# One stage from the first load to the end of the first GEMM: first job tile by tile with its norm, heads normed in place between the weight splits

**Trace summary.** The page is one execution under the profiler, slowest core; times in us unless marked ns, Lnnn a source line. Parts: engine busy times, 40 slices in busy tenths (PEclk is TensorE's granted clock), DMA queues, the critical chain, the costliest instruction groups (busy, mean ns, idle before and its releaser), DMA issues. The chain is left out here.

```text
span 2915.4 us, 34931 instructions
## 1 busy us (share of the span) xinstructions
PE 2578.4 (88%) x12876; PEld 2122.8 (73%) x12876; DVE 1455.9 (50%) x3337; ACT 1023.1 (35%) x2273; POOL 218.3 (7%) x236
## 2 busy tenths in 40 slices
PE   2999984699994668998898999888699999999998
PEld 2888884587894566887666888766587887888877
DVE  3121137675778876512984653168764213233235
ACT  3112125154466443312884223144443213122132
POOL 1000002000002002200220000144000000000000
PEclk9999987589898898999999999999899999999999
DMA  2112130000000005310002124100341111111113
GB/s 92 47 48 79 43 99 0 1 1 1 1 1 1 1 3 196 84 48 15 21 23 64 48 63 150 69 1 1 138 171 52 47 57 45 51 47 47 50 46 147
DMA packets 105083, 153.08 MB, mean 53 GB/s; under 512 B 35409, under 2 KB 49873, under 8 KB 104913
## 3 DMA queue, kind: packets, MB, share of 16 engines
q1 hardware_dynamic: 96464, 125.67, 14.0%
q0 software_dynamic: 3840, 12.59, 1.1%
q10 hardware_dynamic: 4608, 12.58, 1.1%
HBM read 121.44 MB, written 29.36 MB: 52 GB/s over the span
## 5 line engine op out<-in xcount | busy, mean ns | idle before, releaser
L1326 PE MATMUL banks<-mhT,mmwhi 128*128 128x512 f32 x1024 | 316.3, 390 | 3.9 <-ACT qsq L3002 2.8
L1317 PE MATMUL banks<-mmwhi,fT 128*128 128x512 f32 x1024 | 315.9, 390 | 3.7 <-ACT qsq L3002 3.7
L381 PE MATMUL banks<-g1whi,hT 128*128 128x512 f32 (+1 forms) x1024 | 302.0, 379 | 5.7 <-DVE g1wlo L347 5.7
L1301 DVE TENSOR_TENSOR mmwlo<-mmwraw,mmwhi 128x512 fp32r<-128x512 f32 x144 | 97.2, 689 | 369.3 <-ACT mmwhi L1296 369.3
L1296 ACT ACTIVATE mmwhi<-mmwraw 128x512 fp32r<-128x512 f32 x144 | 89.1, 629 | 412.8 <-DMA mmwraw<-in_w_down 207.0
L1326 PEld LDWEIGHTS banks<-mhT,mmwhi 128*128 128x128 f32 x1024 | 191.6, 188 | 45.6 <-ACT qsq L3002 4.5
L1317 PEld LDWEIGHTS banks<-mmwhi,fT 128*128 128x128 f32 x1024 | 191.8, 188 | 45.1 <-ACT qsq L3002 5.4
L381 PEld LDWEIGHTS banks<-g1whi,hT 128*128 128x128 f32 x1024 | 189.5, 189 | 41.0 <-DVE g1wlo L347 5.9
L1326 PE MATMUL banks<-mhT,mmwlo 128*128 128x512 f32 x512 | 199.4, 389 | 0.0
L1317 PE MATMUL banks<-mmwlo,fT 128*128 128x512 f32 x512 | 199.4, 389 | 0.0
L381 PE MATMUL banks<-g1wlo,hT 128*128 128x512 f32 (+1 forms) x512 | 193.8, 379 | 0.0
(11 more groups left out here) (443 smaller groups left out, 5509.9 us busy)
## 6 DMA issues: line engine op xcount, KB each, us to landing
mmwraw<-in_w_up SPq DMA_DIRECT2D x64, 256.0 KB, 2.7
mmwraw<-in_w_down SPq DMA_DIRECT2D x64, 256.0 KB, 2.6
g1raw<-in_w_in SPq DMA_DIRECT2D x56, 256.0 KB, 2.6
g3wraw<-in_w_in SPq DMA_DIRECT2D x40, 256.0 KB, 2.6
qx<-x_scratch SPq DMA_DIRECT2D x16, 512.0 KB, 6.3
xt<-in_x SPq DMA_DIRECT2D x8, 512.0 KB, 6.5
z_scratch<-zst POOLq DMA_DIRECT2D x16, 256.0 KB, 2.6
cw<-in_cmp_w SPq DMA_DIRECT2D x2, 2048.0 KB, 10.0
```

Source lines behind the costliest of these rows:

```text
L381: last = nc.tensor.matmul(out, l, r, start=(k == 0 and i == 0), stop=(k == job.nk - 1 and i == 2))
L1301: self.nc.vector.tensor_tensor(self.lo[n][:, c], self.raw[n][:, c], f32(self.hi[n][:, c]), ALU.subtract)\
L1317: ins = self.nc.tensor.matmul(out, l, r[:, c], start=k == 0 and i == 0, stop=k == self.nk[j] - 1 and i == 2)
L1326: ins = self.nc.tensor.matmul(out, l[:, col], r, start=k == 0 and i == 0, stop=k == self.nk[j] - 1 and i == 2)
```

**Starting point.**

| what | before |
|---|---|
| time, median of 3 runs | 2918.29 us (2917.95 to 2923.05) |
| the profiled execution's own time | 2917.16 us |
| its span | 2915.4 us, 34931 instructions |
| PE (TensorE matmul) busy | 2578.4 us, 88% |
| DVE (VectorE) busy | 1455.9 us, 50% |
| ACT (ScalarE) busy | 1023.1 us, 35% |
| POOL (GpSimd) busy | 218.3 us, 7% |
| DMA packets, bytes | 105083, 153.08 MB |

**Reference program.**

```python
def rms_norm(x, g):
    xf = x.astype(jnp.float32)
    r = lax.rsqrt(jnp.mean(xf * xf, axis=-1, keepdims=True) + RMS_EPS)
    return (xf * r).astype(x.dtype) * g

h = rms_norm(x, norm_g[layer])
proj = h @ w_in[layer]                                   # 1024 x 1024 @ 1024 x 3864
dq, dk, dv, dz, nq, nkv, nz, ng = jnp.split(proj, IN_SPLITS, axis=-1)
dq = rms_norm(per_head(dq), diff_q_norm_g[layer])        # 8 heads of 64
dk = rms_norm(per_head(dk), diff_k_norm_g[layer])        # 8 heads of 64
nq = rms_norm(per_head(nq), nsa_q_norm_g[layer])         # 8 heads of 64
nkv = nkv.reshape(B, T, 6, NSA_KV_HEADS, NSA_HEAD_DIM).transpose(2, 0, 3, 1, 4)
kc = compress(nkv[0], ...); vc = compress(nkv[1], ...)
k_slc = rms_norm(nkv[2], nsa_k_norm_g[layer, 1])         # 2 heads of 64
k_win = rms_norm(nkv[4], nsa_k_norm_g[layer, 2])         # 2 heads of 64
# ... three NSA attentions, the diff attention, gates by sigmoid(ng), silu(dz), silu(nz), w_out, second block
```

**Change tried.** The stages of constants, parameters, norm and first GEMM become one block, `start_stage`; `constants_stage`, `params1_stage`, `norm_transposed`, `transposed_stage`, `gemm_stage` and `silu_store` go away. The class `Weights`, which the later stages use already, is moved up in the file unchanged. The rest of the kernel is as it was.

- The SyncE queue now issues x tile 0 first, then the gain, the first job's 8 weight pieces and x tiles 1 to 7, then the 11 small parameter loads, then the other weights. The second job's pieces have 8 slots of their own; the others reuse 8 slots, each loaded when the job before it is done with that slot (before: a ring of 3).
- The root of the norm is taken tile by tile, and the first job runs tile by tile: a tile's 24 matmuls stand behind the next tile's 8 transposes, on 4 banks, while the transposes use the other 4. The other jobs run step by step as before, in another order; the narrow job (280 columns) is third instead of last, and dv is last.
- The squares, sums, roots and both multiplies of the head norms are put between the weight splits of the later jobs, on ScalarE and VectorE, and are done in place in nq, kv1, kv2, dq and dk. The heads stages keep the split, the transposes and the evacuation.

```diff
-        C = constants_stage(nc, sem, mem, a, S)
-        params1_stage(nc, sem, mem, a, C)
+        C = {}
...
-    norm_transposed(nc, sem, "n1", mem, C, lambda t: xt[t][:], hT[0], hT[1], psum, 40, load_x, x_loaded)
...
-    jobs = [rows_job(kv1, C_NKV), rows_job(nq, C_NQ), rows_job(dq, C_DQ), z_job(3, C_DZ), rows_job(dk, C_DK),
-            rows_job(dv, C_DV), z_job(6, C_NZ),
-            Job(hT, KT, [(w_view(w, C_NKV + 512, 256), 0), (w_view(w, C_NG, 24), 256)], 280, True,
-                act=Take(kv2_act), frees=lambda t: "act")]
-    gemm_stage(nc, sem, "g1", mem, 153, jobs, psum, pool_jobs=pool_jobs)
+    start_stage(nc, sem, mem, a, C, dict(dv=dv, kv2=kv2, gates=gates, dq=dq, dk=dk, nq=nq, kv1=kv1, hT=hT), scr_z, psum)
...
+    KV1, NQ, KV2, DQ, DK, DZ, NZ, DV = range(8)
...
+        kb = 25 if j == NQ else 153
...
+            needs = None if j in (KV1, NQ) else w.release(KV1 if j == KV2 else j - 1, k)
+            steps.append((src, kb + 4 * k, needs))
...
+    SQ_AT = [3 * KT + KT * g for g in range(4)]
...
+        @block.sync
+        def _(sp):
...
+            load_x(0)
+            sp.dma_start(C["gain"][:], a["norm_g"][0].partition_broadcast(P)).then_inc(gain_in, 16)
+            for n in range(4):
+                w.load(sp, n)
+            load_x(1)
+            for n in range(4, KT):
+                w.load(sp, n)
+            for t in range(2, NT):
+                load_x(t)
+            sp.wait_ge(dist_s, 2)
...
+            for n in range(KT, NJ * KT):
+                w.load(sp, n)
...
+        @block.scalar
+        def _(act):
...
+            for t in range(NT):
+                if 1 <= t < NT - 1:
+                    high_part(t + 1)
+                if t + 2 < NT:
+                    square(t + 2)
+                if t >= 4:
+                    w.high(act, KT + 2 * (t - 4))
+                    w.high(act, KT + 2 * (t - 4) + 1)
+                if t:
+                    take(KV1, t - 1)
+            for n in range(2 * KT, NJ * KT):
+                j, k = divmod(n, KT)
+                if k == KT - 1:
+                    for t in range(NT):
+                        take(j - 1, t)
+                w.high(act, n)
...
+                for g in range(4):
+                    if n == SQ_AT[g] + KT:
+                        head_root(g)
+                for g in range(4):
+                    if SQ_AT[g] <= n < SQ_AT[g] + KT:
+                        head_square(g, n - SQ_AT[g])
...
+        @block.vector
+        def _(dve):
+            def prep(t):
+                dve.wait_ge(x_root, t + 1)
+                nc.vector.reciprocal(stat[:, 2, t:t + 1], stat[:, 1, t:t + 1]).then_inc(x_rec, 1)
...
+                nc.vector.scalar_tensor_tensor(out=row[t % 2][:], in0=xt[t % 4][:], scalar=stat[:, 2, t:t + 1],
+                                               in1=C["gain"][:], op0=ALU.mult, op1=ALU.mult).then_inc(rows_ready, 1)
...
+            def head_sum(g, t):
...
+                    nc.vector.tensor_reduce(ssq[:, at:at + nm, t], sq[s % 2][:, 0:nm * HD]
+                                            .rearrange("p (m d) -> p m d", d=HD), AX_X, ALU.add).then_inc(h_used, 1)
...
+            def head_rows(g, t):
...
+                    nc.vector.tensor_tensor(x3, x3, rstd[:, at:at + nm, t].unsqueeze(2).to_broadcast([P, nm, HD]),
+                                            ALU.mult).then_inc(h_n, 1)
...
+                    nc.vector.tensor_tensor(x3, x3, gain(), ALU.mult).then_inc(h_n, 1)
...
+            dve.wait_ge(const_s, 2)
+            nc.vector.tensor_copy(C["dist"][:], it[:]).then_inc(dist_s, 1)
+            nc.vector.tensor_copy(C["wdist"][:], itw[:]).then_inc(dist_s, 1)
+            prep(0)
+            w.low(dve, 0)
+            w.low(dve, 1)
+            low_part(0)
...
+            for n in range(2 * KT, NJ * KT):
+                j, k = divmod(n, KT)
+                if k == KT - 1:
+                    for t in range(NT):
+                        take(j - 1, t)
+                w.low(dve, n)
+                if n == 2 * KT:
+                    params()
+                for g in range(4):
+                    if SQ_AT[g] <= n < SQ_AT[g] + KT:
+                        head_sum(g, n - SQ_AT[g])
+                    if SQ_AT[g] + KT <= n < SQ_AT[g] + 2 * KT:
+                        head_rows(g, n - SQ_AT[g] - KT)
...
+        @block.tensor
+        def _(pe):
...
+            turn(0)
+            products(0, range(0, 4))
+            turn(1)
+            products(0, range(4, KT))
+            for t in range(1, NT):
+                if t + 1 < NT:
+                    turn(t + 1)
+                products(t, range(KT))
+            for j in range(1, NJ):
+                for k in range(KT):
+                    pe.wait_ge(w.lo_ready, KT * j + k + 1)
+                    for t in range(NT):
...
+                        w.rows(j, k, h, k, tile(t), psum[t][:, 0:width[j]], t == NT - 1)
...
-            for s, (t, n) in enumerate(seq):
-                if s >= 2:
-                    act.wait_ge(sq_used, s - 1)
-                w = items[n].nm * HD
-                nc.scalar.activation(tmp[s % 2][:, 0:w], items[n].raw(t), ACT.Square).then_inc(sq_ready, 1)
-            act.wait_ge(sq_used, len(seq))
-            nc.scalar.activation(rstd[:], ssq[:], ACT.Sqrt, scale=1.0 / HD, bias=C["eps"][:]).then_inc(root_ready, 1)
...
-                src = tmp[s % 3][:, 0:it.nm * HD].rearrange("p (m d) -> p m d", m=it.nm)
+                src = it.raw(t).rearrange("p (m d) -> p m d", m=it.nm)
...
-                nc.gpsimd.tensor_tensor(tmp[s % 3][:, 0:it.nm * HD].rearrange("p (m d) -> p m d", m=it.nm),
-                                        it.raw(t).rearrange("p (m d) -> p m d", m=it.nm),
-                                        rstd[:, t, col[n]:col[n] + it.nm].unsqueeze(2).to_broadcast([P, it.nm, HD]),
-                                        ALU.mult).then_inc(scaled, 1)
...
-                nc.vector.tensor_reduce(ssq[:, t, col[n]:col[n] + items[n].nm],
-                                        tmp[s % 2][:, 0:w].rearrange("p (m d) -> p m d", d=HD), AX_X,
-                                        ALU.add).then_inc(sq_used, 1)
...
-                nc.vector.tensor_tensor(x3, x3, it.gain, ALU.mult).then_inc(n_ready, 1)
-                if s >= 1:
-                    lo(s - 1)
-                if s >= 3:
-                    evacuate(s - 3)
-            lo(len(seq) - 1)
-            for s in range(len(seq) - 3, len(seq)):
+                lo(s)
+                if s >= 2:
+                    evacuate(s - 2)
+            for s in range(len(seq) - 2, len(seq)):
                 evacuate(s)
```

More of the change, by code:

```diff
@@ L105, in f32, with __init__, slot, job @@
     return ap.bitcast(F32)
-def constants_stage(nc, sem, mem, a, S):
-    C = {}
+class Weights:
+    IN = 8
+    def __init__(self, nc, sem, mem, name):
+        self.nc, self.mem, self.name = nc, mem, name
+        self.w_in = [sem(f"{name}_w_in{i}") for i in range(self.IN)]
+        self.hi_ready, self.lo_ready, self.used = sem(name + "_w_hi"), sem(name + "_w_lo"), sem(name + "_w_used")
+        self.acc = sem(name + "_acc")
+        self.src, self.needs, self.raw, self.hi, self.lo = [], [], [], [], []
+        self.slots, self.first, self.nk, self.acc0 = {}, [], [], [0]
+        self.arrived, self.width = [], []
+    def slot(self, kb):
+        if kb not in self.slots:
+            m, n = self.mem, self.name
+            self.slots[kb] = (m.at(n + "wraw", kb, [P, 512], F32), m.at(n + "wlo", kb, [P, 512], F32R),
+                              m.at(n + "whi", kb + 2, [P, 512], F32R))
+        return self.slots[kb]
+    def job(self, n_acc, steps, width=512):
+        j = len(self.first)
+        self.first.append(len(self.src))
+        self.nk.append(len(steps))
+        self.acc0.append(self.acc0[-1] + n_acc)
+        for src, kb, needs in steps:
+            raw, lo, hi = self.slot(kb)
+            self.src.append(src if isinstance(src, list) else [(src, lambda r: r[:])])
+            i = len(self.src) - 1
+            self.arrived.append((self.arrived[i - self.IN] if i >= self.IN else 0) + 16 * len(self.src[i]))
+            self.width.append(width)
+            self.needs.append(needs)
+            self.raw.append(raw)
+            self.lo.append(lo)
+            self.hi.append(hi)
+        return j
+    def steps(self, j):
+        return range(self.first[j], self.first[j] + self.nk[j])
+    def release(self, j, k):
+        if k == self.nk[j] - 1:
+            return self.acc, self.acc0[j + 1]
+        return self.used, self.first[j] - j + k + 1
+    def wait_acc(self, eng, j, a):
+        eng.wait_ge(self.acc, self.acc0[j] + a + 1)
+    def load(self, sp, n):
+        if self.needs[n] is not None:
+            sp.wait_ge(*self.needs[n])
+        if n >= self.IN:
+            sp.wait_ge(self.lo_ready, n - self.IN + 1)
+        for src, place in self.src[n]:
+            sp.dma_start(place(self.raw[n]), src).then_inc(self.w_in[n % self.IN], 16)
```

(252 more changed lines are left out.)

462 lines of the change are left out of this document (138 added, 324 removed).

**Forecast.** Three stretches that nothing overlaps were taken to set the end: a serial first 67 us, and two heads stages limited by VectorE. Start -38 us and heads -50 us sum to -88, so 2830 us, range 2812 to 2856.

**Outcome.** Run time went down by 3.5%.

| what | before | after |
|---|---|---|
| time, median (lowest to highest) | 2919.06 us of 4 runs (2917.95 to 2923.05) | 2816.76 us of 4 runs (2814.75 to 2822.95) |
| ratio, 95% interval | | 0.9651 (0.9632 to 0.967) |
| the profiled execution's own time, its span | 2917.16, 2915.4 us | 2822.95, 2820.8 us |
| first square, first product of the GEMM | 29.8, 66.9 us | 4.2, 12.0 us |
| last product of the GEMM | 397.8 us | 359.5 us |

The kernel is 102.3 us faster by the medians. The profiled execution after is the slowest of its four, so the two traces differ by only 94.6 us. They say where it went: 40.1 us up to the compression (38.3 of them up to the last product), 25.6 in the NSA heads (51.2 to 25.6), 31.2 in the diff heads (63.6 to 32.4), 97.0 together at the first diff score; from there to the end the trace after is 2.4 us longer.

The account below looks back on a forecast made before the run.

Parts of the forecast that it names:

- The start: Start up to the first GEMM: x tile 0 issued first brings the first product at about 12 us, 55 earlier; net -38 us.
- transposes between products: First job of the GEMM: the 64 transposes now stand between products and give back 9 us of the start's saving.
- a low clock and waits: First job of the GEMM: a low clock and bubbles while it waits for splits give back about 8 us.
- The later jobs stay bound by matmuls, with head work hidden: Later jobs of the first GEMM: matmuls still set their time, and the head norm work is hidden behind them.
- the way to a slower kernel: First GEMM: head work queued ahead of splits holds up 56 later steps by 1.7 us, 95 in all, 2925 us; slower 0.02.
- The passes of squares: Both heads stages: the pass of squares goes, saving 16 us in the diff stage and 13 in the NSA stage.
- The loops: Both heads stages: gain multiplies leave VectorE, 12.9 us in the diff stage, saving 11 us there and 10 in the NSA stage.

**Why the prediction was right in its sum, and what two of its steps had wrong.**

The kernel became 102.3 us faster (2919.06 to 2816.76, ratio 0.9651, 0.9632 to 0.967); 2830 us was forecast, in a range from 2812 to 2856. The main cause: three stretches in which TensorE worked for less than half of the time became shorter, with its own work nearly unchanged (2578 and 2576 us). By the two traces 40.1 us went before the compression, 25.6 in the NSA heads and 31.2 in the diff heads. x is asked for at 0.8 us instead of 26.1, and its norm overlaps the loads and the first products. The squares, sums, roots and multiplies of the head norms now lie behind the matmuls of the first GEMM, where they cost little: with this head work taken out of the GEMM and the old heads stages put back, the last product came at 358.0 us instead of 359.5 (359.3 to 362.2 in three more traces of the same start), and the kernel took 2875.4 us.

- **The start, forecast -38 us: right in size, one term of it by luck.** With x asked for first, the first product was put at 12 us and came at 12.0. What was to be given back was put at 9 us for transposes between products and 8 us for a low clock and waits while the first job waits for its splits; the trace has 7.3 us of transposes and 6.7 us of waits, and the products take 16.6 us more from first to last. The last product comes 38.3 us earlier. But only 1.7 us of the waits lie in the first job, and the granted clock there is 1.00. The other 5.0 us lie in the later jobs, above all 2.9 us in which TensorE waited for ScalarE to empty a bank of the narrow job, now third. So this term had about the right size for another reason than the one given; 2.6 of the 16.6 us stay unexplained. The forecast did not ask how much the order tile by tile brings: with all tiles turned first, in a queue order made for it, the last product came 15.9 us later, so that 22.4 of the 38.3 us are there without that order, from early loads, one block and an overlapped norm; what each of these three brings was not tried.
- **The later jobs stay bound by matmuls, with head work hidden: right, but for the 5.0 us of waits.** The head work costs 1.3 to 4.2 us by the traces above. So the way to a slower kernel that the prediction named, a GEMM held up by 1.7 us at each of 56 steps, did not come about.
- **The passes of squares, forecast -16 and -13 us: right in kind, slightly low.** They took 16.6 and 14.4 us.
- **The loops, forecast -11 and -10 us because the gain multiplies leave VectorE: this step failed.** The loops fell by 14.6 and 11.2 us, and the multiplies are only a part of the reason. The step took 12.9 us of multiplies from medians and held VectorE's other instructions constant. Put back alone on VectorE, the multiplies took 12.5 us in the diff heads but lengthened the stages by only 8.4 and 5.5 us, less than the 11 and 10 that were forecast for them. A multiply on GpSimd alone, for which nobody waits, lengthened them by 8.1 and 5.4 us, because VectorE's subtractions beside it took 656 ns instead of 412. Both together lengthened them by 18.2 and 13.4 us. So a part of what the loops gained came from GpSimd's multiply leaving, which the forecast did not count: 6.2 of 14.6 and 5.7 of 11.2 us by what the multiplies put back alone leave over, 8.1 and 5.4 by GpSimd's multiply put back alone. The share is not known more closely, as the two put back together make the loops longer than the old ones were. That the loops came out near their forecast is luck: a term that was too large stood beside one that was left out. It was in sight: before the change the small multiplies of the diff heads had a median of 450 ns but a mean of 628, and the mean is what a stage pays.

The Trainium skill, "SBUF — State Buffer", section "Who interferes with whom", states that a VectorE instruction with two SBUF inputs contends with a GpSimd instruction that reads SBUF, and that one with at most one SBUF input, outside the two-port modes, does not. The runs agree: the subtractions and multiplies, both inputs in SBUF, slowed from 412 to 656 ns and from 430 to 763 ns, while copies out of PSUM stayed at 680 and 679 ns.

Of the 13 us between forecast and result, the loops and passes explain 6.8 (56.8 measured in the two heads stages, 50 forecast) and the gap between GEMM and compression 1.8 (3.5 us before, 1.7 after). The rest lies within the runs' own spread: the changed kernel's four runs lie 8.2 us apart.

**What to carry to other kernels.**

Look for stretches in which the engine that sets the total stands idle, and move small work from there behind its long steady stretch, in place and between the splits that feed it; then take it out again to see what it costs there (here 1.3 to 4.2 us for all head norms). When work leaves GpSimd, count what VectorE beside it gains: compare mean and median of VectorE's instructions with two SBUF inputs in that stretch. And an order of queues is made for its neighbours: turning all tiles first in queues built for products in between made a bare chain of 5.63 us a tile, and told something about the order only after the queues were rebuilt.

**What the runs showed of the hardware that was not expected.**

- A 128x256 fp32 multiply on GpSimd, with nobody waiting for it, slowed VectorE's subtractions of the same shape from 412 to 656 ns in the mean, and 128x128 ones from 282 to 517 ns; the copies from PSUM on VectorE stayed at 680 ns and ScalarE's at 596 ns.
- In the first 12 us of the changed kernel, with GpSimd making the constants, the first three 128x512 weight splits on VectorE took 1.24 us in the mean, against a median of 0.69 us over all 64. The same interference may be the cause; that was not tried.
- Transposes that stood between products took 273 ns in the mean; the same transposes with VectorE's steps between them took 428 ns (all tiles turned first), though the granted clock was 1.00 in both stretches. What made the difference stays open.
